# Pieces of H: the high part straight from ScalarE, value and low part on VectorE, products on GpSimd

### What does this kernel compute?

```python
def rms(x):
    xf = x.astype(jnp.float32)
    return (xf * lax.rsqrt(jnp.mean(xf * xf, axis=-1, keepdims=True) + EPS)).astype(x.dtype)

def modulate(x, shift, scale):
    return rms(x) * (1 + scale[:, None]) + shift[:, None]

def layer(x, cx, c, c_ctx, p, pos, ctx_out):
    ...
    h = modulate(x, sh1, sc1)
    hc = modulate(cx, csh1, csc1)
    na, mla, sg, gqa = token_mixing_inputs(h, p, pos)
    ...
    x = x + g1[:, None] * merge_branches(h, (o_na, o_mla, o_sg, o_gqa), p)
    x = x + g2[:, None] * conv_ffn(modulate(x, sh2, sc2), p)
```

### What was edited?

ScalarE writes H_hi straight from the product SQ, with scale and shift in the same call, and no longer writes v. VectorE forms v itself (a multiply and an add in one call per segment) and subtracts H_hi from it. VectorE makes only the first product x times root; GpSimd makes the other seven, each waiting until the buffer it writes has been read by both engines. GpSimd's wait for the spill of x in the second layer moves behind its rotations.

```diff
+            def norm(w):                                   # GpSimd
+                pool.wait_ge(S["newton"], base["newton"] + 2)
+                for k in range(1, KT):
+                    if k >= 2:
+                        pool.wait_ge(S["norm_v"], base["norm_v"] + k - 1)
+                        pool.wait_ge(S["norm_hi"], base["norm_hi"] + k - 1)
+                    nc.gpsimd.tensor_tensor(SQ[k % 2][:, 0:w], X3[:, k, 0:w], NRT[:, 0:w], ALU.mult
+                                            ).then_inc(S["norm_q"], 1)
+                base.advance(**norm_counts())
...
             def norm(ph, w, sc, sh):                       # ScalarE
...
                 for k in range(KT):
-                    v = (NY0, TT)[k % 2]
-                    act.wait_ge(S["norm_u"], base["norm_u"] + k + 1)
-                    if k >= 2:
-                        act.wait_ge(S["norm_lo"], base["norm_lo"] + k - 1)
+                    if k:
+                        act.wait_ge(S["norm_q"], base["norm_q"] + k)
+                    else:
+                        act.wait_ge(S["norm_u"], base["norm_u"] + 1)
                     for c, (s0, sn) in enumerate(segs(w)):
-                        ins = op(v[:, s0:s0 + sn], SQ[k % 2][:, s0:s0 + sn], ACT.Identity,
+                        ins = op(H_hi[:, k, s0:s0 + sn], SQ[k % 2][:, s0:s0 + sn], ACT.Identity,
                                  scale=MOD[:, c, sc + k:sc + k + 1], bias=MOD[:, c, sh + k:sh + k + 1])
-                    ins.then_inc(S["norm_v"], 1)
-                    act.wait_ge(S["norm_v"], base["norm_v"] + k + 1)
-                    op(H_hi[:, k, 0:w], v[:, 0:w], ACT.Copy).then_inc(S["norm_hi"], 1)
+                    ins.then_inc(S["norm_hi"], 1)
...
-            def norm(ph, w):                               # VectorE
+            def norm(ph, w, sc, sh):
...
-                def lo(k):
+                tt(SQ[0][:, 0:w], X3[:, 0, 0:w], NRT[:, 0:w], ALU.mult).then_inc(S["norm_u"], 1)
+                dve.wait_ge(S["norm_u"], base["norm_u"] + 1)
+                for k in range(KT):
+                    v = (NY0, TT)[k % 2]
+                    if k:
+                        dve.wait_ge(S["norm_q"], base["norm_q"] + k)
+                    for c, (s0, sn) in enumerate(segs(w)):
+                        ins = nc.vector.tensor_scalar(v[:, s0:s0 + sn], SQ[k % 2][:, s0:s0 + sn],
+                                                      MOD[:, c, sc + k:sc + k + 1], MOD[:, c, sh + k:sh + k + 1],
+                                                      ALU.mult, ALU.add)
+                    ins.then_inc(S["norm_v"], 1)
+                    dve.wait_ge(S["norm_v"], base["norm_v"] + k + 1)
                     dve.wait_ge(S["norm_hi"], base["norm_hi"] + k + 1)
-                    sub(H_lo[:, k, 0:w], (NY0, TT)[k % 2][:, 0:w], H_hi[:, k, 0:w]).then_inc(S["norm_lo"], 1)
-
-                for k in range(KT):
-                    wait(dve, "norm_v", base["norm_v"] + k - 1 if k >= 2 else 0)
-                    tt(SQ[k % 2][:, 0:w], X3[:, k, 0:w], NRT[:, 0:w], ALU.mult).then_inc(S["norm_u"], 1)
-                    if k:
-                        lo(k - 1)
-                lo(KT - 1)
+                    sub(H_lo[:, k, 0:w], v[:, 0:w], H_hi[:, k, 0:w]).then_inc(S["norm_lo"], 1)
```

More of the change, by code:

```diff
@@ L69 @@
 adab_loaded cb_silu mod_acc mod_fold sq_sum x_head x_reloaded x_spilled out_stored
-sq ss y0 newton norm_u norm_v norm_hi norm_lo
+sq ss y0 newton norm_u norm_q norm_v norm_hi norm_lo
 in_raw y_sq in_zn in_hi in_lo rope_shuf rope_step kr_copy nv_copy nv_tr nv_store tok_copy
@@ L259, in norm_counts @@
 def norm_counts():
-    return dict(sq=KT, ss=1, y0=1, y_sq=1, newton=2, norm_u=KT, norm_v=KT, norm_hi=KT, norm_lo=KT)
+    return dict(sq=KT, ss=1, y0=1, y_sq=1, newton=2, norm_u=1, norm_q=KT - 1, norm_v=KT, norm_hi=KT, norm_lo=KT)
 MERGE_COUNTS = dict(sub_gemm=3 * KT, br_copy=NBR * KT, gate_sig=NBR * KT, gate_mul=NBR * KT,
@@ L500, in rotate @@
                     tt(dl, dl, s, ALU.add).then_inc(S["rope_step"], 1)
+            base = Base()
+            def norm(w):
[7 more added lines that the diff above has]
+                base.advance(**norm_counts())
             def load_mod(q, j):
@@ L532, in _ @@
                     pool.dma_start(x_spill, XY[:, :]).then_inc(S["x_spilled"], 16)
+                norm(T)
                 wait(pool, "mask_step", NHEAD * l)
@@ L536, in _ @@
                 pool.dma_start(SGB[:, :, :], sg_bs[l]).then_inc(S["sg_loaded"], 16)
-                if l:
-                    pool.wait_ge(S["x_spilled"], 16)
                 begin(pool, p0 + PH_NORM1 + 1, "act", "dve")
@@ L542, in _ @@
                 rotate(l)
+                base.advance(newton=in_counts(l)["newton"])
+                wait(pool, "x_spilled", 16 * l)
                 pool.wait_ge(S["sg_lo"], 2 * (l + 1))
@@ L565, in _ @@
                 pool.dma_start(X3[:, KT - 1, 0:w], x3[:, KT - 1, 0:w]).then_inc(S["x_reloaded"], 16)
+                begin(pool, p0 + PH_NORM2, "act", "dve")
+                norm(w)
         @block.tensor
@@ L1669, in _ @@
                         split_lo(b, b + 1)
-                norm(p0 + PH_NORM1, T)
+                norm(p0 + PH_NORM1, T, SC1 + ADA_T * l, SH1 + ADA_T * l)
                 halve_gains(l)
@@ L1681, in _ @@
                 end(dve, "dve")
-                norm(p0 + PH_NORM2, w)
+                norm(p0 + PH_NORM2, w, SC2, SH2)
                 end(dve, "dve")
```

### Where does the old version spend its time?

The page is one execution under the profiler, slowest core; times in us unless marked ns, Lnnn a source line. Parts: engine busy times, 40 slices in busy tenths (PEclk is TensorE's granted clock), DMA queues, the critical chain, the costliest instruction groups (busy, mean ns, idle before and its releaser), DMA issues.

```text
span 2498.4 us, 34870 instructions
## 1 busy us (share of the span) xinstructions
PE 2307.5 (92%) x12802; PEld 1911.7 (77%) x12802; DVE 1339.0 (54%) x1880; ACT 955.4 (38%) x1383; POOL 159.6 (6%) x170
## 2 busy tenths in 40 slices
PE   5989998899999889999999978799999997999998
PEld 5767866788888768888888866586778876878776
DVE  6455456566667365425524455536745555545444
ACT  3454456422223253213312344445633334423232
POOL 2112001000000000000000001210100000000000
PEclk9899999999999989999999989899999998999999
DMA  6111110244444211111121131120145552222222
GB/s 270 43 42 51 60 38 18 76 136 143 135 143 145 82 40 61 59 59 59 59 67 55 64 111 59 51 68 21 43 143 173 170 171 67 93 93 85 92 93 101
DMA packets 58509, 221.20 MB, mean 89 GB/s; under 512 B 6608, under 2 KB 6608, under 8 KB 57760
## 3 DMA queue, kind: packets, MB, share of 16 engines
q1 hardware_dynamic: 44384, 160.46, 19.3%
q0 software_dynamic: 14016, 59.26, 6.9%
HBM read 214.45 MB, written 5.24 MB: 88 GB/s over the span
## 4 chain that ended last, share of the span: by engine, by line
PE 84%; ACT 5%; DVE 5%; issue 3%; DMA 2%; DVEq 1%; SPq 0%; ACTq 0%
PE PS L575 81%; PE PS L825 3%; ACT XY L970 1%; ACT TM L970 1%; ACT W_hi L970 1%; DMA RA<-w_ada 1%; DVE XY L1281 1%; DVE F_lo L1278 1%; ACT F_hi L970 1%; DVE RA L1281 0%; DVE TM L1281 0%; ACT RA L970 0%; DMA XY<-x_in 0%; DVEq L435 0%; DVE W_lo L1278 0%
## 5 line engine op out<-in xcount | busy, mean ns | idle before, releaser
L1278 DVE TENSOR_TENSOR W_lo<-W_st,W_hi 128x1024 fp32r<-128x1024 f32 x278 | 344.7, 1241 | 821.5 <-ACT W_hi L970 801.5
L575 PE MATMUL PS<-H_hi,W_hi 128*128 128x512 f32 x2240 | 687.7, 364 | 68.1 <-DVE H_lo L1278 36.7
L575 PE MATMUL PS<-H_lo,W_hi 128*128 128x512 f32 x2240 | 674.4, 358 | 0.0
L575 PE MATMUL PS<-H_hi,W_lo 128*128 128x512 f32 x2240 | 673.8, 358 | 0.0
L970 ACT ACTIVATE W_hi<-W_st 128x1024 fp32r<-128x1024 f32 x278 | 293.7, 1057 | 903.1 <-PE PS L575 893.6
L575 PEld LDWEIGHTS PS<-H_hi,W_hi 128*128 128x128 f32 x2240 | 376.0, 193 | 144.5 <-issue 71.4
L575 PEld LDWEIGHTS PS<-H_lo,W_hi 128*128 128x128 f32 x2240 | 374.2, 193 | 64.9 <-issue 1.7
L575 PEld LDWEIGHTS PS<-H_hi,W_lo 128*128 128x128 f32 x2240 | 372.3, 192 | 63.1
L575 PE MATMUL PS<-F_hi,W_hi 128*128 128x512 f32 (+1 forms) x952 | 290.7, 360 | 26.5 <-DVE F_lo L1278 14.5
L575 PE MATMUL PS<-F_lo,W_hi 128*128 128x512 f32 (+1 forms) x952 | 287.6, 356 | 0.0
L575 PE MATMUL PS<-F_hi,W_lo 128*128 128x512 f32 (+1 forms) x952 | 287.2, 356 | 0.0
(11 more groups left out here) (130 smaller groups left out, 2081.1 us busy)
## 6 DMA issues: line engine op xcount, KB each, us to landing
W_st<-w_all SPq DMA_DIRECT2D x278, 512.0 KB, 3.4
RA<-w_mod POOLq DMA_DIRECT2D x40, 512.0 KB, 3.6
TM<-w_mod POOLq DMA_DIRECT2D x40, 512.0 KB, 3.8
RA<-w_ada SPq DMA_DIRECT2D x8, 512.0 KB, 8.8
XY<-bias_na POOLq DMA_DIRECT2D x2, 1792.0 KB, 8.1
RA<-w_mod SPq DMA_DIRECT2D x6, 512.0 KB, 8.3
XY<-x_in SPq DMA_DIRECT2D x4, 768.0 KB, 11.5
x_spill<-XY POOLq DMA_DIRECT2D x1, 3072.0 KB, 10.3
```

Of the source, the lines that this page charges most:

```text
L575: return nc.tensor.matmul(o, lhsT, rhs, start=start, stop=stop)
L1278: return nc.vector.tensor_tensor(o, a, b, f)
```

### What were the times without the change?

| what | before |
|---|---|
| median of three runs | 2503.54 us |
| profiled execution, its own time | 2500.07 us |
| its span | 2498.4 us |
| busy TensorE / VectorE / ScalarE / GpSimd | 2307.5 / 1339.0 / 955.4 / 159.6 us |
| chain that ended last: TensorE / ScalarE / VectorE | 84% / 5% / 5% |
| mean of VectorE's low part of a weight, 128x1024 (278 of them) | 1.241 us |
| VectorE's low part of H, 128x768 (24) and 128x512 (8), median | 0.958 us |
| TensorE's waits for the low part of H, 4 times in all | 36.7 us |

### Did it help?

Change in run time: +2.0%.

The kernel with the change takes 2554.8 us (median of 4 runs, 2542.25 to 2561.05 us) against 2502.9 us for the kernel before (4 runs): the ratio is 1.0197, 95% interval 1.0161 to 1.0233. It is slower by about 50 us. The profiled execution took 2542.25 us, its span is 2540.5 us; it is the fastest of the four, and its span is 42.1 us longer than that of the kernel before (2498.4 us), less than the loss of the medians.

What follows compares the result with a forecast made beforehand. TensorE was taken to end each stage, with GpSimd and VectorE taking turns per piece after the change. Three 768-column stages (17 us) plus one of 512 (4 us) made 21, less slack 18 us: 2521 us, range 2510 to 2533.

Steps and rivals of the forecast that it cites:

- TensorE ends the stage, 1.9 us behind the last low part: In each norm before the change, TensorE bounds the stage, starting the last piece of H 1.9 us after its low part.
- GpSimd and VectorE work in turns, which makes a piece 2.9 to 3.3 us: Per 768-column piece: GpSimd product 1.9 us, low part 0.96, perhaps VectorE's value 0.4; 2.9 to 3.3 us instead of 2.1.
- The first low part comes no earlier, at about 4.3 us, the last at about 26.4 us: In a 768-column norm: first low part about 4.3 us, then seven pieces at 3.15 us each, reaching 26.4 us.
- The stage ends 5.7 us later in the three norms of 768 columns, about 4 us in the one of 512, in sum some 18 us: Stage ends across four norms: three of 768 columns lose 17 us, one of 512 perhaps 4; 21 less slack, 18 us.
- slack: Over the four norms' summed delay: an unspecified deduction taking the forecast loss from 21 us to about 18 us.
- The strongest way to the other side: In the norms, engines do not hold each other up: pieces under 2.1 us, four starts 0.9 us earlier, 2500 us; faster 0.04.

### Why the size of the forecast was wrong

The forecast was a loss of 18 us (2521 us, 2510 to 2533); the kernel lost about 50 us. The main cause of the measured outcome is a queue. GpSimd issues its loads in the order of its program, and the change put seven products, which wait for the norm, ahead of three small loads for the spatial gating, which do not: issued at 43.8 us before, they left at 74.1 us, as the seventh product ended. TensorE's program asks for those loads before it starts on the pieces of H (the wait on `sg_loaded` ahead of the input stage). So in the first norm of each layer TensorE did not begin behind the first piece, 4.4 us after the first product x times root, but 26 us after it, when all eight pieces were done, and its own 17 us of products came on top instead of alongside. With the loads put back in front, and nothing else changed, the kernel took 2516.2 us, ratio 1.0069 to the kernel before instead of 1.0197: 32 of the 50 us. The kernel before with only these loads issued late lost 29 us (2530.55 against 2501.21 us).

The rest, 0.0069 or 17 us, comes of GpSimd's products and VectorE's two operations together: they hold each other up, and a piece takes 3.27 us instead of 2.07. With GpSimd left out, and VectorE making the product of the next piece ahead of the low part of this one, the ratio is 1.000 (0.998 to 1.002). With the products on GpSimd and the value left on ScalarE it is 0.9996 (0.9979 to 1.0013).

Point by point:

- *TensorE ends the stage, 1.9 us behind the last low part.* Right for the kernel before. Such a lag hides part of a delay: the run that only moved the products to GpSimd stretched the piece to 2.52 us, its last low parts came 8.4 us later in sum, and the norms ended 5.0 us later in its trace; the kernel's time showed no loss.
- *GpSimd and VectorE work in turns, which makes a piece 2.9 to 3.3 us.* Right: 3.27 us with the change. Its parts were a product of 1.9 us by estimate (1.81 us where GpSimd was not held up), a low part of 0.96 us, and a value that had been put at 0.4 us with no row behind it. The value alone takes 0.87 us; beside GpSimd its record is 2.35 us, of which 0.6 us lie after the end of GpSimd's product. So this term was too small, by 0.2 to 0.5 us. A third product buffer did not change the piece (3.29 us), so it is not the hand-over of buffers.
- *The first low part comes no earlier, at about 4.3 us, the last at about 26.4 us.* Right: 4.2 and 25.6 us after the first product (the last piece, with no product beside it, took only 1.8 us).
- *The stage ends 5.7 us later in the three norms of 768 columns, about 4 us in the one of 512, in sum some 18 us.* This is the step that failed, in the two first norms of a layer. It took for granted that TensorE starts at the first low part, as it did before. That held for the second norm of each layer (5.9 and 1.9 us later) but in the first norms the end moved by 21.6 and 21.9 us. With the loads in front the four norms ended 5.6, 6.0, 4.6 and 1.9 us later, 18.0 us in sum: the forecast was the price of the change without its reordering of one queue. That it met this sum so exactly is luck. The terms came to 21 us, the norm of 512 columns was put at 4 us and measured 1.9, and the "slack" that brought 21 down to 18 had no row behind it.
- *The strongest way to the other side, engines that do not hold each other up.* It did not come true: a piece took 3.27 us and not under 2.1, and every run with products on GpSimd shows the turns.

The step could have been read beforehand. The whole diff puts GpSimd's `norm(T)` ahead of the loads (the cut of it shown above leaves these lines out), and the trace of before shows that GpSimd issued the loads at 43.83 to 44.90 us, 7 us before the norm's first product. What was missing was the question who waits for them.

The Trainium skill, SBUF — State Buffer, section "Who interferes with whom", says that VectorE and GpSimd share one pair of SBUF ports as an exclusive lock held for a whole instruction, and that a VectorE operation with two SBUF inputs contends with a GpSimd operation that reads SBUF. The traces agree: where only products and low parts met, products took 2.42 us instead of 1.81 and low parts 2.48 us instead of 0.96. The same section lists `tensor_scalar` among the operations that can take the pair, under conditions on its operands; here the value's 0.87 us became 2.35 us; no run tests the port by itself.

### What carries over to other kernels?

When work is moved to an idle engine, go through that engine's queue and ask of each instruction that will now stand behind the new work, loads above all, who waits for it; the engine's idle time says nothing about that. Two engines that take turns can be slower than one: here VectorE alone made a piece in 2.52 us, with GpSimd's help it took 3.27 us. And a slower producer can cost less than its delay where its consumer lags behind it: at 2.52 us a piece instead of 2.07 the kernel's time showed no loss, at 3.27 us it showed 17 us.

### What did the runs show of the hardware?

A VectorE operation that looks slow in the records may be one that waits for its turn with GpSimd. The value's record grew from 0.87 to 2.35 us although it has one SBUF tensor as input (and two scalars per partition). In the change the low part started just ahead of GpSimd's product (55.28 and 55.33 us) and kept its 0.96 us, while the product's record was stretched from 1.81 to 2.57 us. With the value left on ScalarE each operation started while the other engine's was still open, and both records were stretched (medians of 2.48 us for the low part in the first norm, a mean of 2.42 us for the product). So in these rows the operation that starts second carries the wait in its record, and neither record alone gives the cost of the operation.
